# Moving the modulation steps of the third layer's two gate rows out of the down products

### What does this kernel compute?

```python
mod = einsum('bd,dm->bm', silu(c), w_mod[i]) + b_mod[i]       # 1024 x 6144 per layer
sh_a, sc_a, gt_a, sh_f, sc_f, gt_f = split(mod, 6)
h = modulate(rmsnorm(x, g_mix_pre[i]), sh_a, sc_a)
x = x + gt_a * rmsnorm(attention(h) @ w_o[i], g_mix_post[i])
h = modulate(rmsnorm(x, g_ffn_pre[i]), sh_f, sc_f)
gate = causal_depthwise_conv(h @ w_ffn_gate[i], w_conv[i], b_conv[i])   # no conv in the second block
y = (silu(gate) * (h @ w_ffn_up[i])) @ w_ffn_down[i]
x = x + gt_f * rmsnorm(y, g_ffn_post[i])                      # no post norm in the second block
```

### What does the change do?

Five lines of the table change (the diff's line numbers after are one higher than before):

```diff
-    _spread([(2, 1)], halves(START["ffn", 1] + 8, START["ffn", 1] + 46))
-    _spread([(2, 0), (2, 2)], halves(START["ffn", 1] + 46, START["ffn", 1] + 64))
+    _spread([(2, 1), (2, 2)], halves(START["ffn", 1] + 4, START["ffn", 1] + 46))
+    _spread([(2, 0)], halves(START["ffn", 1] + 46, START["ffn", 1] + 64))
     _spread([(2, 3)], heads(2, 6, 10))
     _spread([(2, 4)], heads(2, 16, 19))
-    _spread([(2, 5), (3, 1), (3, 0)], halves(START["ffn", 2] + 6, START["ffn", 2] + 44), 0, 20)
-    _spread([(3, 0), (3, 2), (3, 3)], halves(START["ffn", 2] + 44, START["ffn", 2] + 62), 4, 24)
+    _spread([(2, 5)], heads(2, 19, 27))
+    _spread([(3, 1), (3, 0), (3, 2)], halves(START["ffn", 2] + 6, START["ffn", 2] + 44), 0, 20)
+    _spread([(3, 2), (3, 3)], halves(START["ffn", 2] + 44, START["ffn", 2] + 62), 4, 16)
```

### Where does the old version spend its time?

The page is one execution under the profiler, slowest core; times in us unless marked ns, Lnnn a source line. Parts: engine busy times, 40 slices in busy tenths (PEclk is TensorE's granted clock), DMA queues, the critical chain, the costliest instruction groups (busy, mean ns, idle before and its releaser), DMA issues.

```text
span 1359.1 us, 20885 instructions
## 1 busy us (share of the span) xinstructions
PE 1308.8 (96%) x8142; PEld 1141.2 (84%) x8142; DVE 1079.4 (79%) x1691; ACT 768.9 (57%) x1330; POOL 45.3 (3%) x74
## 2 busy tenths in 40 slices
PE   6999999999999899999989999899999899999998
PEld 5898899998798699997777786688888799888887
DVE  6887888887868788789887886798887887877753
ACT  5755845453756575554574666775543644755541
POOL 0022000000024000000000000000000000000000
PEclk9999999999999899999999999999999999999999
DMA  9966577779577544667834433178788576357550
GB/s 381 358 259 230 178 303 283 266 290 370 194 292 277 182 156 166 255 256 274 339 125 155 171 121 128 63 265 312 290 295 337 219 268 263 136 189 295 222 206 34
DMA packets 46613, 319.45 MB, mean 235 GB/s; under 512 B 5217, under 2 KB 5809, under 8 KB 9522
## 3 DMA queue, kind: packets, MB, share of 16 engines
q1 hardware_dynamic: 46514, 318.11, 61.7%
HBM read 316.99 MB, written 1.10 MB: 234 GB/s over the span
## 4 chain that ended last, share of the span: by engine, by line
PE 65%; DVE 16%; DMA 8%; ACT 6%; issue 4%; SPq 0%; ACTq 0%; DVEq 0%
PE mat L667 10%; PE mat L702 6%; PE mat L704 6%; PE mat L703 6%; DVE wlo L1735 6%; PE mat L740 6%; PE mat L742 6%; PE mat L744 6%; PE mat L666 5%; DMA raw<-in_down 4%; ACT whi L1228 3%; DVE raw L1762 3%; PE mat L1117 2%; PE mat L1119 2%; PE mat L1118 2%
## 5 line engine op out<-in xcount | busy, mean ns | idle before, releaser
L1735 DVE TENSOR_TENSOR wlo<-raw,whi 128x1024 fp32r<-128x1024 f32 x393 | 476.5, 1224 | 147.2 <-ACT whi L1228 145.4
L1228 ACT ACTIVATE whi<-raw 128x1024 fp32r<-128x1024 f32 x393 | 406.0, 1052 | 202.6 <-DMA raw<-in_down 79.1
L702 PE MATMUL mat<-hHL,whi 128*128 128x256 f32 x1080 | 308.7, 286 | 3.1 <-DVE tmp L2285 2.9
L703 PE MATMUL mat<-hHL,whi 128*128 128x256 f32 x1080 | 306.0, 283 | 0.0
L704 PE MATMUL mat<-hHL,wlo 128*128 128x256 f32 x1080 | 305.9, 283 | 0.0
L1762 DVE SCALAR_TENSOR_TENSOR raw<-raw,cB 128x1024 f32<-128x1024 f32 x180 | 218.2, 1222 | 9.9 <-ACT cB L1366 5.9
L667 PE MATMUL mat<-hHL,whi 128*128 128x512 f32 x616 | 219.6, 396 | 0.0
L702 PEld LDWEIGHTS mat<-hHL,whi 128*128 128x128 f32 x1080 | 207.3, 192 | 7.9 <-DVE tmp L2285 4.5
L703 PEld LDWEIGHTS mat<-hHL,whi 128*128 128x128 f32 x1080 | 207.4, 192 | 0.1
L704 PEld LDWEIGHTS mat<-hHL,wlo 128*128 128x128 f32 x1080 | 207.4, 192 | 0.0
L666 PE MATMUL mat<-hHL,wlo 128*128 128x256 f32 x616 | 172.2, 280 | 0.3
(11 more groups left out here) (241 smaller groups left out, 1890.7 us busy)
## 6 DMA issues: line engine op xcount, KB each, us to landing
raw<-in_mod SPq DMA_DIRECT2D x89, 1024.0 KB, 5.5
raw<-in_qkv SPq DMA_DIRECT2D x46, 1024.0 KB, 6.9
raw<-in_gate SPq DMA_DIRECT2D x44, 1024.0 KB, 5.4
raw<-in_up SPq DMA_DIRECT2D x44, 1024.0 KB, 5.0
raw<-in_down SPq DMA_DIRECT2D x44, 1024.0 KB, 6.0
raw<-in_wo SPq DMA_DIRECT2D x16, 1024.0 KB, 6.1
begin<-in_mod SPq DMA_DIRECT2D x6, 1024.0 KB, 15.4
gtb<-gates SPq DMA_DIRECT2D x8, 512.0 KB, 7.3
```

Of the source, the lines that this page charges most:

```text
L702: pe.matmul(o, wh[:, k, :], hH[:, k, :], start=(k == 0), stop=False)
L703: pe.matmul(o, wh[:, k, :], hL[:, k, :], start=False, stop=False)
L1228: act.activation(whi[:, n % NSPL, :], raw[:, f % NRAW, 1024 * h:1024 * h + 1024], ACT.Copy).then_inc(s_hi, 1)
L1735: dve.tensor_tensor(out=wlo[:, n % NSPL, :], in0=raw[:, f % NRAW, 1024 * h:1024 * h + 1024], in1=whi[:, n % NSPL, :].bitcast(f32), op=ALU. ...
```

### How long did it take before?

| | |
|---|---|
| median of three runs | 1357.39 us |
| the profiled execution, its span | 1360.33 us, 1359.1 us |
| TensorE (PE) busy | 1308.8 us, 96% |
| VectorE (DVE) busy | 1079.4 us, 79% |
| ScalarE (ACT) busy | 768.9 us, 57% |
| loaded by DMA | 319.45 MB, 235 GB/s |

### Faster or slower?

Slower: a run takes 0.56% more time than it did.

The changed kernel takes 1367.04 us (median of 14 runs, 1364.69 to 1370.92), the kernel before 1359.52 in the runs beside it. The ratio is 1.0056, 95% interval 1.0044 to 1.0067: slower by 6.0 to 9.1 us, some 7.6. The forecast was 1363.7, +6.3 on a median of three runs, 1357.39, with a range of 1354 to 1369. With the median of fourteen as its base it would have been 1365.8: of the 3.3 us that it is short, 2.1 are the base.

A forecast was written before the change was run, and what follows sets the result against it. The prediction took TensorE's work plus its idle time, some 50 us, to bound the kernel. Its terms, −3.80 − 3.15 + 7.43 + 5.8 = +6.3 on 1357.39, gave 1363.7 us, range 1354.0 to 1369.0.

The forecast's parts named there:

- Second layer, gate/up, +7.43: Second layer's gate/up: stall of 3.69 at the first convolution, 1.57 and 2.17 in two rounds with two pairs; +7.43 us.
- rival C: Clock falls behind waits: slower TensorE eats gate/up's later stalls, and the third layer's last heads lose 3.05 us; chance 0.12.
- Second layer, down, −3.80: Second layer's down products: 24 steps become 16, eight modulation chunks four, so the stage takes 60.36; −3.80 us.
- Third layer, last heads, +5.8: Third layer's attention: eight single steps behind the weights lengthen slots from 3.97 to 4.47 and delay the output product; +5.8 us.
- Third layer, down, −3.15: Third layer's down products: 20 steps become 12, ten chunks six, so the stage takes the fourth layer's 60.13; −3.15 us.
- A: VectorE's idle time in gate/up and attention takes the moved steps, only the down products change: 1350.4 us; chance 0.10.
- B: About half the delays: gate/up costs 4.45, the attention slots 2.9, total 1357.8 us, no change; chance 0.19.

The follow-up runs named there:

- row 2 alone: Kernel before with only row 2 moved from the second layer's down products to its gate/up, row 5 left in place: 1363.33 us, ratio 1.0018.
- the early pairs: Kernel before with row 1's first two pairs moved ahead of the second layer's first gate/up convolution, row 2 left in the down: 1360.46 us, ratio 1.0013.
- the run with row 2 out of the way: Kernel before with row 2 moved from the second layer's down into the last slots of its attention: 1368.29 us, ratio 1.0066.
- row 5 alone: Kernel before with only row 5 moved into the third layer's last heads, the fourth layer's rows following: 1364.63 us, ratio 1.0031.

### Why was the prediction right, step by step?

*Second layer, gate/up, +7.43: measured +7.45 (and +7.31 with row 2 alone).* The wait at the first convolution was 3.59 for 3.69. The rounds came out as worked out: two windows of the trace after, with two pairs, took 13.16 and 13.70 from convolution to convolution, for 13.15 and 13.75. But the waits behind the first were 0.94 in place of 1.57 + 2.17. The clock had fallen for 6.10 us, which loses 3.05 and let VectorE catch up: 3.59 + 0.94 + 3.05 = 7.58. So the sum came as forecast, by other waits: the forecast had taken the clock at full speed. This is the first half of rival C, which said that a slower TensorE eats the stalls behind it. With row 2 alone the waits were 3.58 and 1.87, with a shorter fall, and the stage is as long: the sum is set by VectorE's rounds, and the clock only decides how TensorE waits. That a fall alone costs is shown by the early pairs, where nothing behind covered it.

*Second layer, down, −3.80: −4.13 in the profiles, −3.78 against the mean of three.* Shown by itself in the run with row 2 out of the way. But it is not row 2's alone: the early pairs got the same 4 us with row 2 still in the down, TensorE coming later and VectorE spared a pair. In the changed kernel TensorE comes late too, and the down gives its 4 us only once. The forecast put the loss on late chunks; the trace before has 1.00 of TensorE's 2.57 among the pairs on VectorE, and 1.56 behind a late load.

*Third layer, last heads, +5.8: +5.95 (and +5.77 alone).* The slot of 4.47 and the last output wait came as worked out. Where the step stands in the slot is the cause, shown by the same steps ahead of the weights. The second half of rival C, the clock behind the wait of 2.36, came too, for 3.12 us, and cost 0.2 instead of 3.05: in the run with row 5 alone TensorE waited 0.64 for the output's split behind these transposes, and here the slow transposes took the place of that wait. That run's two waits, and the window behind the first:

```profile
865.93 0.63 PE L1164 MATMUL mat<-ident,cB 128*128 128x128 f32 x4 [2.36 <-ACT xn L1649]
...
868.88 0.70 PE L741 MATMUL mat<-whi,oHL 128*128 128x512 f32 x2 [0.64 <-DVE oHL L2209]
```
```profile
866.00:872.00 6.00, 5.24 (x31) 4.33 (x32) 4.64 (x9) 5.46 (x15) 0.00 (x0) 1.00 0.16 25
```

*Third layer, down, −3.15: the mis-sized term.* The profile showed −3.14, and that it agrees so well is luck: both numbers come from the one execution of the kernel before, and on average about 0.9 was there to gain. Why loads come faster in one execution than in another is open. With 0.9 in its place the sum is 7.45 − 3.78 + 5.95 − 0.90 = +8.7, with 3.14 it is 6.5; the measured +7.6 (6.0 to 9.1) takes in both.

*Rivals.* A (VectorE's idle time takes the steps) fell: its idle time was in the slot, and the steps stood beside it. The Trainium skill (Perfetto Trace Analysis, Identifying the Most-Contended Engine) calls VectorE's occupancy a fair measure of how close the engine is to its limit. Read as room for more work, the trace bears it out for the steps ahead of the weights, 3.97 a slot, and not for the order of the change, 4.47. B (half the delays) fell, both delays came in full.

### What carries over to other kernels?

VectorE's idle time took a step only where the step stood at the wait in its program order (slots of 3.97 against 4.47): in a loop, find the wait and put the filler right ahead of the waiting instruction, not behind the loop's last result. Count filler by the round, against the other engine's period: here a round had room for one pair and not for two. A loss read from one execution, above all one that hangs on loads, should be seen in a second before it is put into a sum, and a delay ahead of a stage that already waits may be given back there, as 4 of 5.25 us were.

### What had not been expected

- A chunk whose two steps stand far apart blocks the ring of loads: with four buffers, one that was not free until 542.3 left SP without an issue from 527.46 to 542.35. The kernel before has the same stop, and it shows as a loss only where the next load is wanted at once.
